# The two coarsest score levels of the first mixer: fewer stationary keys, and plain copies by ScalarE in place of masked copies by VectorE

## The chip, the cores and the metric

The kernel runs on one core of a Trainium2 chip. The metric is the device time of one execution in microseconds (us). The engines are named as in the profile: PE is TensorE's matmuls, PEld its weight loads, DVE is VectorE, ACT is ScalarE, POOL is GpSimd, SP is SyncE, which here issues nearly all DMAs.

## What is computed

A decoder trunk of two layers on 256 tokens of width 1024. Each layer is a mixer followed by a mixture of 32 experts whose weights (6 MB an expert, fp32) stream in from HBM. The first layer's mixer has two groups of four heads with a gated causal recurrence; group A (HGRN2) has 128 key channels a head, group B (GLA) has 64. The reference writes the part inside a chunk like this:

```python
b = jnp.cumsum(gc, axis=2)
rel = jnp.where(causal, b[:, :, :, None, :] - b[:, :, None, :, :], -jnp.inf)
scores = jnp.einsum('bhtd,bhsd,bhtsd->bhts', qc, kc, jnp.exp(rel))
o_intra = jnp.einsum('bhts,bhsv->bhtv', scores, vc)
```

A score of query t and key s is a sum over channels of q, k and the decay between s and t, and counts only for s up to t.

## The kernel before

**Levels.** The decay can't be taken out of the sum over channels at one stroke, so the kernel builds the scores by levels, `LEVELS = (64, 32, 16, 8, 4, 2, 1)`. At the level of half-length h the 128 tokens of a tile are cut into blocks of 2h; only pairs with the key in a block's first half and the query in its second half count. Both sides are multiplied by a decay relative to the block's middle (`gap` on DVE subtracts, `exp_level` on ACT takes exponentials, `decay` on DVE multiplies), PE multiplies them (`scores_A`, `scores_B`), and the result is put from a PSUM bank into the score matrices `SA` and `SB` in SBUF (`keep_A`, `keep_B` on DVE). Level index i is 0 for the diagonal (a multiplication with the identity), 1 to 7 for the levels, and 8 for the block that joins the two tiles of tokens. Levels of 64 and 32 tokens are i = 1 and i = 2. PE computes more products than count, so `keep` is a `copy_predicated` under a mask of the level (L1956); the masks come from HBM by way of POOL (`pool_set` 7).

**Order.** All engines run one hand-written loop over i = 3 to 8, and group B lags A by `LAG = 2` levels. In step i, DVE does `gap_A(i)`, `gap_B(i-2)`, `keep_A(i-2)`, `decay_A(i)`, `keep_B(i-4)`, `decay_B(i-2)` and `rest_step(0, 7+i)`. ACT does `exp_A(i)`, `exp_B(i-2)`, `round_step(0, 7+i)`, and in odd steps `keep(g)`, which reads a finished projection. PE does `project(6+i)` (24 matmuls of 512 columns, L868 to L870), `scores_A(i)`, `scores_B(i-2)`. The `round_step` (L1473) rounds a weight half to fp32r and `rest_step` (L1818) subtracts the rounded part; `project(7+i)` of PE's next step needs both halves, so it waits for `rest_step(0, 7+i)`. A ring of waits follows from this: `rest_step` waits for `round_step`, DVE's next `gap_A` stands behind `rest_step`, ACT's `exp_A` waits for `gap_A`, and the next `round_step` stands behind `exp_A` and `exp_B` on ACT.

**After the loop** DVE does `keep_A(7)`, the folding of router weights, `gap_B(7)`, `keep_B(5)` and `decay_B(7)`, for which PE waits in `scores_B(7)`; then follow `heads(0)` (scores times values, L1158), `scores_B(8)`, the norms, the output projection, the router and the experts. SP issues the loads of weights each time PE has finished with a buffer.

**Names of the places.** L1098 is `scores_A(1)`, L1103 `scores_A(2)` to `scores_A(7)`, L1132 all of `scores_B`, L1090 `scores_A(8)`. L1920 is `gap`, L1928 and L1929 are `decay`, L1950 and L1956 `keep`. L1397 is the helper of all activations. An fp32 matmul is two instructions in the profile.

Of the kernel before, what the change touches and what calls it, by code (L numbers as in the profile page):

```python
# [33 lines left out]
P = 128  # L34
# [23 lines left out]
LEVELS = (64, 32, 16, 8, 4, 2, 1)  # L58
# [88 lines left out]
def trunk(nc, x_in, even_w_in, even_w_out, odd_w_in, odd_w_out, gla_w_up, rglru_w_r, rglru_w_i,  # L147
# [7 lines left out]
    with ExitStack() as ctx:  # L155
# [690 lines left out]
        def _(pe):  # L846
# [192 lines left out]
            def even_mixer():  # L1039
# [29 lines left out]
                def second_halves(v, h):  # L1069
                    return v.rearrange("p (n c) -> p n c", c=2 * h)[:, :, h:]  # L1070

                def scores_A(i):
# [15 lines left out]
                    if i == len(LEVELS) + 1:  # L1088
                        for h in range(HEADS):
                            ins = pe.matmul(bank[2][:, h * P:(h + 1) * P], buf[:, h, 0:P], buf[:, h, P:2 * P], start=True, stop=True)  # L1090
                    else:
                        half = LEVELS[i - 1]
                        for a in range(TT):
                            for h in range(HEADS):
                                part, at = buf[:, h, a * P:(a + 1) * P], (a * HEADS + h) * 64
                                out = bank[0 if i % 2 else 2]
                                if half == 64:
                                    ins = pe.matmul(out[0:64, at:at + 64], part[:, 0:64], part[:, 64:P], start=True, stop=True,  # L1098
                                                    tile_position=(0, 0))
                                    continue  # L1100
                                for b in range(2):
                                    block = part[:, 64 * b:64 * b + 64]
                                    ins = pe.matmul(out[64 * b:64 * b + 64, at + 32 * b:at + 32 * b + 32], block,  # L1103
                                                    second_halves(block, half), start=True, stop=True, tile_position=(0, 64 * b))
                    ins.then_inc(scores_ready_A, 1)

                def scores_B(i):
# [13 lines left out]
                    for a in tiles:  # L1121
                        for m in range(2):
                            for parity in range(2):
# [3 lines left out]
                                if cross:  # L1127
                                    query = queries[rows, m, P:2 * P]
                                elif i:
                                    query, size = second_halves(query, LEVELS[i - 1]), 64  # L1130
                                at = (a * 2 + m) * size
                                ins = pe.matmul(bank[(1, 3)[parity] if i % 2 else 6 + parity][:, at:at + size], key, query,  # L1132
                                                start=True, stop=True)
                                if a == tiles[-1] and m == 1:
                                    ins.then_inc(scores_ready_B, 1)

# [250 lines left out]
        def _(act):  # L1387
# [87 lines left out]
            def even_mixer():  # L1475
# [46 lines left out]
                    f(dst, bank[4 + m][:, 0:T], ACT.Copy, scale=(64.0 ** -0.5, 1.0)[m // 2]).then_inc(bqk_kept, 1)  # L1522
                exp_A(2)
                round_step(0, 9)
                for i in range(3, len(LEVELS) + 2):
                    exp_A(i)
                    exp_B(i - LAG)
                    round_step(0, 7 + i)
                    if i % 2:
                        keep((i - 3) // 2)  # L1530
# [180 lines left out]
        def _(dve):  # L1711
# [178 lines left out]
            def even_mixer():  # L1890
# [69 lines left out]
                def keep_A(i):  # L1960
# [4 lines left out]
                        return  # L1965
                    dve.wait_ge(scores_ready_A, 2 + i)
                    dve.wait_ge(scores_kept_A, 1 + i)
                    if i == 1:
                        dve.wait_ge(pool_set, 7)
                    keep(i, SA[:, 0:1024], bank[0 if i % 2 else 2], scores_kept_A)  # L1970

                def keep_B(i):
                    for q in range(2):
                        dve.wait_ge(scores_ready_B, 2 * i + q + 1)
                        if i:
# [31 lines left out]
                for i in range(3, len(LEVELS) + 2):  # L2007
                    gap_A(i)
                    gap_B(i - LAG)
                    keep_A(i - 2)  # L2010
                    decay_A(i)
                    if i - LAG == 1:
                        dve.wait_ge(bqk_scaled, 2)
                    if i - LAG >= 2:
                        keep_B(i - LAG - 2)
                    decay_B(i - LAG)
                    rest_step(0, 7 + i)
# [314 lines left out]
```

## Time and profile before

| | us |
|---|---|
| median of 3 runs | 1122.97 |
| fastest, slowest | 1121.64, 1123.62 |
| the profiled execution: its own time | 1122.99 |
| the profiled execution: its span, first to last instruction | 1121.2 |
| PE busy in the span | 851.4 |
| DVE busy | 352.0 |
| ACT busy | 259.9 |

The span leaves out 1.8 us of the profiled execution's time, which lie around it; that execution stands 0.02 us from the median. The granted TensorE clock was 0.952 of full speed over the span and 1.00 in all of the first mixer. The mixer of the first layer fills about the first 150 us. Until 263 us the experts of layer 0 follow each other at PE's pace, then at the pace of the weights' DMA. Busy time is an average over these stages; the rows further down are read from the stage that the change touches.

### The profile page before, as it was taken

The page shows a single profiled execution, that of the slowest core. Times are in us where ns is not written, and L with a number is a line of the kernel's source. Part 1 is how long each engine was busy: PE and PEld are TensorE (multiplying, and loading weights), DVE is VectorE, ACT ScalarE, POOL GpSimd, SP SyncE. Part 2 cuts the span into 40 slices and gives each one's busy share as a digit, 9 for nine tenths or more (in the row PEclk, how much of TensorE's full clock was granted, in tenths as well). Part 3 has the DMA queues.
Part 4 walks back from the last instruction along what each step waited for, and adds up shares of the span by engine and source line. Part 5 has one row for each costly group of instructions (what it writes and reads, how often), then busy time and mean ns, then how long its engine had stood idle before and what let it go on. Part 6 is the DMA issues. An engine that isn't in the chain of part 4 may idle for free.

```text
span 1121.2 us, 25789 instructions
## 1 busy us (share of the span) xinstructions
PE 851.4 (76%) x10478; PEld 534.0 (48%) x10479; DVE 352.0 (31%) x835; ACT 259.9 (23%) x510; POOL 9.0 (1%) x20
## 2 busy tenths in 40 slices
PE   8999987777676666666689998777776666666665
PEld 8978964434333333333359895443333333333333
DVE  6899741112111111101138964212111111110112
ACT  7646541111100000000037653111100100000002
POOL 1000000000000000000010000000000000000000
PEclk9999999999989898989899999999988989898899
DMA  9845799999999999999999699999999999999995
GB/s 361 320 180 211 297 369 415 428 431 432 431 431 432 430 430 433 430 433 431 429 415 387 241 386 376 413 426 432 431 431 432 430 431 432 431 433 432 430 429 232
DMA packets 50190, 442.97 MB, mean 395 GB/s; under 512 B 4320, under 2 KB 5792, under 8 KB 23648
## 3 DMA queue, kind: packets, MB, share of 16 engines
q1 hardware_dynamic: 49872, 441.53, 94.3%
q8 instruction: 33, 0.54, 0.2%
q10 hardware_dynamic: 144, 0.52, 0.1%
q0 software_dynamic: 128, 0.26, 0.1%
q14 instruction: 13, 0.11, 0.0%
HBM read 441.25 MB, written 1.05 MB: 394 GB/s over the span
## 4 chain that ended last, share of the span: by engine, by line
DMA 47%; PE 37%; DVE 7%; ACT 4%; issue 3%; SPq 1%; DVEq 0%; ACTq 0%
DMA up_pairs<-in_moe_w_dram 47%; PE low_banks L1333 13%; PE low_banks L1351 4%; PE sums_of_x L868 3%; PE sums_of_x L870 3%; PE sums_of_x L869 3%; PE low_banks L1309 2%; DVE w_lo L1818 2%; PE sums_of_x L1362 1%; PE sums_of_x L1365 1%; PE low_banks L1318 1%; PE low_banks L868 1%; DVE gates L2238 1%; PE low_banks L869 1%; PE low_banks L870 1%
## 5 line engine op out<-in xcount | busy, mean ns | idle before, releaser
L1333 PE MATMUL low_banks<-up_pairs,gates 128*32 128x256 f32 x4096 | 277.3, 431 | 116.0 <-DMA up_pairs<-in_moe_w_dram 103.0
L1333 PEld LDWEIGHTS low_banks<-up_pairs,gates 128*32 128x32 f32 x4096 | 141.9, 123 | 235.8 <-DMA up_pairs<-in_moe_w_dram 112.3
L1351 PE MATMUL low_banks<-weights,gates 128*32 128x256 f32 x2016 | 122.1, 382 | 82.4 <-DVE gates L2244 51.2
L2242 DVE TENSOR_TENSOR gates<-gates,low_banks 128x128 f32<-128x128 f32 x64 | 18.4, 288 | 392.7 <-ACT gates L1397 392.7
L1351 PEld LDWEIGHTS low_banks<-weights,gates 128*32 128x32 f32 x2016 | 62.8, 109 | 141.2 <-issue 82.6
L1397 ACT ACTIVATE gates<-low_banks 128x128 f32<-128x128 f32 x64 | 17.8, 278 | 411.9 <-PE low_banks L1333 411.9
L2238 DVE TENSOR_TENSOR gates<-low_banks,vecs 128x256 f32<-128x256 f32 x64 | 27.2, 425 | 260.9 <-PE low_banks L1318 260.9
L1309 PE MATMUL low_banks<-y_T,gates 128*32 128x256 f32 x1024 | 68.5, 385 | 13.9 <-issue 9.6
L1818 DVE TENSOR_TENSOR w_lo<-weights,w_hi 128x2048 fp32r<-128x2048 f32 x28 | 64.0, 2287 | 14.7 <-ACT w_hi L1473 14.5
L1648 ACT COPY gates<-low_banks 128x256 f32<-128x256 f32 x64 | 23.8, 372 | 190.3 <-PE low_banks L1351 190.3
L1642 ACT COPY gates<-low_banks 128x256 f32<-128x256 f32 x64 | 23.8, 373 | 161.1 <-PE low_banks L1309 161.1
L1473 ACT CAST w_hi<-weights 128x2048 fp32r<-128x2048 f32 x28 | 53.4, 1908 | 17.0 <-PE sums_of_x L870 10.7
L1309 PEld LDWEIGHTS low_banks<-y_T,gates 128*32 128x32 f32 x1024 | 27.6, 109 | 49.3 <-issue 38.7
L2229 DVE TENSOR_SCALAR gates<-consts,gates,scale 128x32 f32 x128 | 32.5, 298 | 55.4 <-issue 54.8
L1365 PE MATMUL sums_of_x<-gates 32*128 32x256 f32 x512 | 36.7, 400 | 15.6 <-ACT gates L1648 15.6
L1362 PE MATMUL sums_of_x<-gates 32*128 32x256 f32 x512 | 36.7, 400 | 15.6 <-ACT gates L1648 15.6
L2234 DVE TENSOR_SCALAR gates<-consts,gates 128x128 f32 x128 | 38.3, 341 | 0.0
L1365 PEld LDWEIGHTS sums_of_x<-gates 32*128 32x128 f32 x512 | 23.1, 184 | 31.7 <-ACT gates L1648 31.0
L1362 PEld LDWEIGHTS sums_of_x<-gates 32*128 32x128 f32 x512 | 23.1, 184 | 31.7 <-ACT gates L1648 31.0
L868 PE MATMUL sums_of_x<-y_hi,w_hi 128*128 128x256 f32 x128 | 36.8, 288 | 0.2
L869 PE MATMUL sums_of_x<-y_lo,w_hi 128*128 128x256 f32 x128 | 36.2, 283 | 0.0
L870 PE MATMUL sums_of_x<-y_hi,w_lo 128*128 128x256 f32 x128 | 36.2, 283 | 0.0
(307 smaller groups left out, 1092.0 us busy)
## 6 DMA issues: line engine op xcount, KB each, us to landing
up_pairs<-in_moe_w_dram SPq DMA_DIRECT2D x114, 2048.0 KB, 33.3
weights<-in_moe_w_dram SPq DMA_DIRECT2D x58, 2048.0 KB, 39.2
up_pairs<-in_moe_w_dram SPq DMA_DIRECT2D x24, 1024.0 KB, 10.6
weights<-in_even_w_in_dram SPq DMA_DIRECT2D x5, 2048.0 KB, 10.0
weights<-in_moe_w_dram SPq DMA_DIRECT2D x8, 1024.0 KB, 22.6
weights<-in_odd_w_in_dram SPq DMA_DIRECT2D x4, 2048.0 KB, 20.6
up_pairs<-in_moe_w_dram SPq DMA_DIRECT2D x8, 512.0 KB, 8.1
weights<-in_even_w_in_dram SPq DMA_DIRECT2D x3, 1024.0 KB, 10.4
```

The lines of the kernel that those rows point to most:

```text
L868: pe.matmul(dst, a_hi, b_hi, start=start, stop=False, skip_group_check=shared)
L869: pe.matmul(dst, a_hi, b_lo, start=False, stop=False, skip_group_check=shared)
L870: return pe.matmul(dst, a_lo, b_hi, start=False, stop=stop, skip_group_check=shared)
L1309: ins = pe.matmul(bank[0][PASS * q:PASS * (q + 1), 0:T], pick[:, a, :], kept[:, a, q * T:(q + 1) * T], start=(a == 0), stop=(a == TT - 1), ...
L1333: ins = pe.matmul(bank[2][PASS * j:PASS * (j + 1), 0:T], got_T[:, k % 2, k // 2, :], up[:, k, :, j * P:(j + 1) * P], start=(k == 0), stop= ...
L1351: ins = pe.matmul(bank[3][PASS * q:PASS * (q + 1), T:2 * T], hid_T[:, c, :], rows_of_c[:, q * T:(q + 1) * T], start=(c == 0), stop=(c == Q ...
L1362: ins = pe.matmul(dst, y_tok[rows, part], spread_T[rows, :], start=False, stop=True, tile_position=(PASS * q, 0), skip_group_check=True)
L1365: ins = pe.matmul(dst, spread_T[rows, part], y_tok[rows, :], start=False, stop=True, tile_position=(PASS * q, 0), skip_group_check=True)
L1473: act.copy(hi, raw_w).then_inc(hi_set.sem, splits_of(l, i))
L1818: tt(lo, raw_w, hi.bitcast(F32), ALU.subtract).then_inc(lo_set.sem, splits_of(l, i))
L2234: ts(spread[:, a, :].rearrange("p (q s) -> p q s", q=Q), numbers.unsqueeze(1).to_broadcast([P, Q, PASS]), place[:, a, bass.ds(e, 1)], gate ...
L2238: tt(got_T[:, :, :, :], bank[1][:, 0:T].rearrange("p (s q t) -> p s q t", s=2, q=Q), w.rearrange("p (q s) -> p s q", s=2).unsqueeze(3).to_ ...
```

## The change

For levels i = 1 and i = 2 three things change. (1) PE: in group B, `scores_B(1)` takes 64 keys as stationary columns in place of 128, and `scores_B(2)` becomes two matmuls a tile of tokens, each with 32 keys and 32 queries (32 instructions in place of 16); in group A, `scores_A(2)` takes 32 keys in place of 64, in the same number of instructions. Every product of these levels now counts, so no mask is needed. (2) The four copies `keep_A(1)`, `keep_A(2)`, `keep_B(1)`, `keep_B(2)` (six `copy_predicated` instructions) leave DVE. (3) ACT gets `copy_A` behind `exp_A` in steps 3 and 4, and `copy_B` behind `exp_B` in steps 5 and 6: one copy of 512 elements a partition for `copy_A(1)`, two of 256 for `copy_A(2)`, two of 256 for `copy_B(1)`, and four of 128 for `copy_B(2)`. They stand ahead of `round_step` in ACT's order, and they wait for the same counts of `scores_ready` and `scores_kept` as the DVE copies did. DVE's wait for the masks moves from `keep_A(1)` to `keep_B(0)`.

```diff
--- before.py
+++ after.py
@@ -1098,9 +1098,10 @@
                                     ins = pe.matmul(out[0:64, at:at + 64], part[:, 0:64], part[:, 64:P], start=True, stop=True,
                                                     tile_position=(0, 0))
                                     continue
+                                keys_of = 32 if half == 32 else 64
                                 for b in range(2):
-                                    block = part[:, 64 * b:64 * b + 64]
-                                    ins = pe.matmul(out[64 * b:64 * b + 64, at + 32 * b:at + 32 * b + 32], block,
+                                    block, rows = part[:, 64 * b:64 * b + 64], slice(64 * b, 64 * b + keys_of)
+                                    ins = pe.matmul(out[rows, at + 32 * b:at + 32 * b + 32], block[:, 0:keys_of],
                                                     second_halves(block, half), start=True, stop=True, tile_position=(0, 64 * b))
                     ins.then_inc(scores_ready_A, 1)
 
@@ -1127,10 +1128,22 @@
                                 if cross:
                                     query = queries[rows, m, P:2 * P]
                                 elif i:
-                                    query, size = second_halves(query, LEVELS[i - 1]), 64
+                                    size = 64
                                 at = (a * 2 + m) * size
-                                ins = pe.matmul(bank[(1, 3)[parity] if i % 2 else 6 + parity][:, at:at + size], key, query,
-                                                start=True, stop=True)
+                                out = bank[(1, 3)[parity] if i % 2 else 6 + parity]
+                                if i == 1:
+                                    ins = pe.matmul(out[0:64, at:at + 64], key[:, 0:64], query[:, 64:P], start=True, stop=True,
+                                                    tile_position=(64 * parity, 0))
+                                elif i == 2:
+                                    for b in range(2):
+                                        first = 64 * b
+                                        ins = pe.matmul(out[first:first + 32, at + 32 * b:at + 32 * b + 32], key[:, first:first + 32],
+                                                        query[:, first + 32:first + 64], start=True, stop=True,
+                                                        tile_position=(64 * parity, first))
+                                else:
+                                    if i and not cross:
+                                        query = second_halves(query, LEVELS[i - 1])
+                                    ins = pe.matmul(out[:, at:at + size], key, query, start=True, stop=True)
                                 if a == tiles[-1] and m == 1:
                                     ins.then_inc(scores_ready_B, 1)
 
@@ -1522,9 +1535,38 @@
                     f(dst, bank[4 + m][:, 0:T], ACT.Copy, scale=(64.0 ** -0.5, 1.0)[m // 2]).then_inc(bqk_kept, 1)
                 exp_A(2)
                 round_step(0, 9)
+                def copy_level(i, dst, src, kept):
+
+                    n = dst.shape[1] // P
+                    dst, src = dst.rearrange("p (n t) -> p n t", t=P), src[:, 0:n * 64].rearrange("p (n t) -> p n t", t=64)
+                    if i == 1:
+                        ins = act.copy(dst[0:64, :, 64:P], src[0:64, :, :])
+                    else:
+                        for b in range(2):
+                            rows = slice(64 * b, 64 * b + 32)
+                            ins = act.copy(dst[rows, :, 64 * b + 32:64 * b + 64], src[rows, :, 32 * b:32 * b + 32])
+                    ins.then_inc(kept, 1)
+
+                def copy_A(i):
+
+                    act.wait_ge(scores_ready_A, 2 + i)
+                    act.wait_ge(scores_kept_A, 1 + i)
+                    copy_level(i, SA[:, 0:1024], bank[0 if i % 2 else 2], scores_kept_A)
+
+                def copy_B(i):
+
+                    for q in range(2):
+                        act.wait_ge(scores_ready_B, 2 * i + q + 1)
+                        act.wait_ge(scores_kept_B, 2 * (i - 1) + q + 1)
+                        copy_level(i, SB[:, q * 768:q * 768 + 512], bank[(1, 3)[q] if i % 2 else 6 + q], scores_kept_B)
+
                 for i in range(3, len(LEVELS) + 2):
                     exp_A(i)
+                    if i - 2 <= 2:
+                        copy_A(i - 2)
                     exp_B(i - LAG)
+                    if 1 <= i - LAG - 2 <= 2:
+                        copy_B(i - LAG - 2)
                     round_step(0, 7 + i)
                     if i % 2:
                         keep((i - 3) // 2)
@@ -1965,11 +2007,11 @@
                         return
                     dve.wait_ge(scores_ready_A, 2 + i)
                     dve.wait_ge(scores_kept_A, 1 + i)
-                    if i == 1:
+                    keep(i, SA[:, 0:1024], bank[0 if i % 2 else 2], scores_kept_A)
+
+                def keep_B(i):
+                    if i == 0:
                         dve.wait_ge(pool_set, 7)
-                    keep(i, SA[:, 0:1024], bank[0 if i % 2 else 2], scores_kept_A)
-
-                def keep_B(i):
                     for q in range(2):
                         dve.wait_ge(scores_ready_B, 2 * i + q + 1)
                         if i:
@@ -2007,11 +2049,12 @@
                 for i in range(3, len(LEVELS) + 2):
                     gap_A(i)
                     gap_B(i - LAG)
-                    keep_A(i - 2)
+                    if i - 2 > 2:
+                        keep_A(i - 2)
                     decay_A(i)
                     if i - LAG == 1:
                         dve.wait_ge(bqk_scaled, 2)
-                    if i - LAG >= 2:
+                    if i - LAG == 2 or i - LAG - 2 > 2:
                         keep_B(i - LAG - 2)
                     decay_B(i - LAG)
                     rest_step(0, 7 + i)
```

## Rows read from the trace of the kernel before

**Rows 1.** The page, part 4: what the chain that ended last is made of.

```profile
DMA 47%; PE 37%; DVE 7%; ACT 4%; issue 3%; SPq 1%; DVEq 0%; ACTq 0%
```

**Rows 2.** Window: us, PE, PEld, DVE, ACT, POOL busy (instructions), PE clock, DMA, GB/s.

```profile
70.00:80.00 10.00, 10.00 (x84) 8.22 (x83) 9.99 (x17) 5.85 (x8) 0.00 (x0) 1.00 0.35 136
```

**Rows 3.** Windows where the first experts start, same columns.

```profile
160.00:165.00 5.00, 3.79 (x68) 1.98 (x60) 1.71 (x6) 0.28 (x1) 0.00 (x0) 1.00 0.82 282
165.00:170.00 5.00, 3.84 (x52) 2.10 (x56) 0.42 (x1) 1.09 (x3) 0.00 (x0) 1.00 1.01 424
```

**Rows 4.** DVE timeline: start us, busy us, instruction [idle before it <- releaser].

```profile
65.34 2.29 DVE L1818 TENSOR_TENSOR w_lo<-weights,w_hi 128x2048 fp32r<-128x2048 f32 x1 [0.45 <-ACT w_hi L1473]
67.55 1.22 DVE L1920 TENSOR_TENSOR y_T<-weights 128x1024 f32<-128x1024 f32 x1
...
69.29 0.74 DVE L1956 COPY_PREDICATED weights<-masks,low_banks 128x512 f32<-128x512 uint8 x1
...
73.07 2.28 DVE L1818 TENSOR_TENSOR w_lo<-weights,w_hi 128x2048 fp32r<-128x2048 f32 x1
...
78.95 0.77 DVE L1956 COPY_PREDICATED weights<-masks,low_banks 128x256 f32<-128x256 uint8 x2
...
80.29 2.28 DVE L1818 TENSOR_TENSOR w_lo<-weights,w_hi 128x2048 fp32r<-128x2048 f32 x1
...
87.55 2.28 DVE L1818 TENSOR_TENSOR w_lo<-weights,w_hi 128x2048 fp32r<-128x2048 f32 x1
...
98.22 1.30 DVE L1956 COPY_PREDICATED weights<-masks,low_banks 128x512 f32<-128x512 uint8 x1
99.85 0.69 DVE L1928 TENSOR_TENSOR y_T<-y_T,weights 128x512 f32<-128x512 f32 x1 [0.33 <-ACT y_T L1397]
...
104.60 1.30 DVE L1956 COPY_PREDICATED weights<-masks,low_banks 128x512 f32<-128x512 uint8 x1
105.69 0.85 DVE L1853 TENSOR_TENSOR vecs<-vecs 128x288 f32<-128x288 f32 x2
```

**Rows 5.** ACT (ScalarE) in order of time, same columns.

```profile
68.80 1.77 ACT L1397 ACTIVATE y_T<-y_T 128x512 f32<-128x512 f32 x4 [1.14 <-DVE y_T L1920]
...
78.19 1.92 ACT L1473 CAST w_hi<-weights 128x2048 fp32r<-128x2048 f32 x1
...
85.48 1.90 ACT L1473 CAST w_hi<-weights 128x2048 fp32r<-128x2048 f32 x1
...
115.07 0.65 ACT L1554 COPY weights<-sums_of_x 128x256 f32<-128x256 f32 x2 [0.27 <-PE sums_of_x L1132]
```

**Rows 6.** The chain that ended last, 30 to 160 us: start, us, what.

```profile
97.52 0.85 ACT gates L1397 x2
...
98.67 1.15 ACT y_T L1397 x2
...
110.13 2.88 PE low_banks L1158 x24
```

**Rows 7.** PE in order of time, same columns as rows 4.

```profile
60.62 0.50 PE L868 MATMUL sums_of_x<-w_hi,act_hi 128*128 128x512 f32 x1 [0.86 <-DVE w_lo L1818]
...
66.29 1.12 PE L1103 MATMUL low_banks<-weights 128*64 128x32 f32 x32
67.34 1.11 PE L1132 MATMUL low_banks<-gates 64*128 64x64 f32 x16
68.38 0.50 PE L868 MATMUL sums_of_x<-w_hi,act_hi 128*128 128x512 f32 x1
...
109.02 1.11 PE L1132 MATMUL low_banks<-gates 64*128 64x64 f32 x16 [0.25 <-DVE gates L1929]
```

**Rows 8.** ACT groups by form: shapes xcount | busy us, mean ns.

```profile
L1554 ACT COPY weights<-sums_of_x 128x256 f32<-128x256 f32 x2 | 0.6, 376 | 0.3 <-PE sums_of_x L1132 0.3
...
L1536 ACT COPY weights<-low_banks 128x512 f32<-128x512 f32 x1 | 0.6, 563 | 0.0
```

**Rows 9.** The page, part 5: the ACT group of 128 elements out of PSUM.

```profile
L1397 ACT ACTIVATE gates<-low_banks 128x128 f32<-128x128 f32 x64 | 17.8, 278 | 411.9 <-PE low_banks L1333 411.9
```

More of the change, by code:

```diff
@@ L1967, in keep_A @@
                     dve.wait_ge(scores_kept_A, 1 + i)
-                    if i == 1:
-                        dve.wait_ge(pool_set, 7)
                     keep(i, SA[:, 0:1024], bank[0 if i % 2 else 2], scores_kept_A)
                 def keep_B(i):
+                    if i == 0:
+                        dve.wait_ge(pool_set, 7)
                     for q in range(2):
```

## The prediction

> **What bounds the kernel now.** I read first what the chain that ended last is made of [rows 1]: 47% is the weights' DMA and 37% PE, with 7% DVE and 4% ACT. So a change in the first mixer counts only if it moves the point from which the weights flow without a hole. The windows at the start of the experts show that point [rows 3]: from 160 to 165 us the DMA share is 0.82 at 282 GB/s, in the next 5 us it is 1.01 at 424 GB/s. That hole ends when PE is done with the first expert's buffers and SP may issue again. From there on the bytes and the rate are fixed. If the mixer ends later or earlier by some time, the hole's end moves by as much, and so does the end of the kernel. I take this passage as one to one.
>
> Inside the mixer the window from 70 to 80 us [rows 2] shows PE busy 10.00 of 10 us, DVE 9.99, ACT 5.85, and the DMA at 136 GB/s. PE and DVE both look full there, and ACT looks like the engine with room. The busy share doesn't decide, though; the waits do, and they have to be followed step by step [rows 4, 5, 7]. In steps 4 to 7 neither DVE nor PE has an idle time in its timeline. PE's turn takes 7.78 us and DVE's about 7.25, so DVE runs ahead of PE. After step 8 this turns round: `scores_B(7)` at 109.02 us waited 0.25 us for DVE's `decay_B(7)` [rows 7], and behind it the chain goes on over `heads(0)` at 110.13 [rows 6]. So what counts in the end is when DVE comes to `decay_B(7)`.
>
> DVE's own pace hangs on the ring of `gap_A`, `exp_A`, `exp_B`, `round_step`, `rest_step`. I compare at each `rest_step` when ACT had the rounded half ready. In step 3 DVE sat idle 0.45 us for it (65.34) [rows 4]. In step 5 `round_step` ran from 78.19 for 1.92 us, to 80.11, and `rest_step` began at 80.29: ACT had 0.18 us to spare. In step 6 it ran from 85.48 for 1.90, to 87.38, against 87.55: 0.17 us to spare [rows 4, 5]. ACT's 4 us of idle time in each turn lie behind `round_step`, while DVE subtracts and makes the next gap; the copies are put ahead of it. That is the heart of the forecast: ACT is idle, but not there.
>
> **The price of a copy on ACT.** A copy of 512 elements out of PSUM takes 0.563 us and one of 256 takes 0.376 [rows 8]; two of 256 back to back took 0.65 together [rows 5], so the second adds 0.27. An instruction in a row thus adds about 0.10 less than its duration: 0.46 for 512 elements and 0.27 for 256. For 128 elements the nearest row has 0.278 [rows 9]; less 0.10 that is 0.18, and by the step from 512 to 256 (0.19 for 256 elements, 0.10 for 128) it would be 0.17. I take 0.17. Rows of 64 or 32 partitions are not in the trace; I take them like 128 ones. So `copy_A(1)` costs 0.46, `copy_A(2)` 0.54, `copy_B(1)` 0.54, `copy_B(2)` 4 x 0.17 = 0.68. From above, each copy at its full duration, and the short ones at that of 256 elements: 0.56, 0.75, 0.75, 1.50. From below nothing speaks for less than the increments; I let 0.3 off their sum.
>
> The Trainium skill (ScalarE: Activation LUTs, What ACT_TABLE_LOAD costs) gives 186 ns plus 0.833 ns an element for an activation without pointer operands, less 93 ns back to back; the rows' 563 and 376 ns are a little below its 613 and 399. By it the copies would add 0.52, 0.61, 0.61 and 0.80 us, and the sum below would end 0.25 us later.
>
> **Step by step.**
>
> Step 3. `copy_A(1)` stands between `exp_A(3)` and `exp_B(1)`. DVE already waits for `round_step` here, so `rest_step(0, 10)` comes later by all of 0.46 us. The `keep_A(1)` taken from DVE ran while DVE would have waited for `exp_A(3)` anyway. Lateness 0.46.
>
> Step 4. `keep_A(2)` ran from 69.29 for 0.74 us, to 70.03 [rows 4]. `exp_A(4)` began at 68.80 [rows 5] and two activations of 512 take 1.15 [rows 6], to 69.95, and `decay_A(4)` needs both. So taking away `keep_A(2)` frees 0.08 us at most; I count nothing. On ACT the four exponentials end at 70.57, then 1.90 of rounding makes 72.47, and `rest_step` began at 73.07 [rows 4]: 0.60 spare, which hides the 0.54 of `copy_A(2)`. It is near the edge; at its upper price it would add some 0.15. Lateness stays 0.46.
>
> Step 5. `keep_B(1)` (0.77) is gone from DVE, but `copy_B(1)` puts 0.54 ahead of `round_step`, which had 0.18 spare: +0.36. Lateness 0.82. The 0.67 us that DVE gets back it spends waiting.
>
> Step 6. `copy_B(2)`, 0.68 against 0.17 spare: +0.51. Lateness 1.33.
>
> Step 7 has no copies any more, `keep_B(3)` is on DVE as before: both engines move together. Lateness 1.33.
>
> Step 8. `exp_A(8)` did not wait for DVE but for ACT itself: `keep(2)` came at 97.52, when PE had finished a projection, and `exp_A(8)` only at 98.67 [rows 6]. DVE's `keep_A(6)` (98.22) was over before it: `decay_A(8)` at 99.85 waited 0.33 us [rows 4]. The same instruction with nothing to wait for behind it, at 104.60, lets the next begin at 105.69, 1.09 later [rows 4]; so DVE could have begun `decay_A(8)` at 99.31, and 0.54 us of lateness vanish here. 1.33 - 0.54 = 0.79. From there to `decay_B(7)` DVE goes without a hole, so `scores_B(7)` begins 0.79 us later than at 109.02.
>
> PE. `scores_A(2)` loads fewer columns, but soon behind it PE waited 0.86 us for `rest_step(0, 9)` (60.62) [rows 7], which the change doesn't move: nothing gained. `scores_B(1)`: 16 instructions from 67.34 to 68.38, 65 ns each; with 64 stationary columns like L1103, whose 32 took 1.05 us (66.29 to 67.34) [rows 7], 33 ns each: 0.52 less. `scores_B(2)`: 32 in place of 16 at 33 ns each, 1.05 for 1.04: nothing (bounds: half of it, and 32 at 65 ns, 1.04 more). But `project(10)` behind `scores_B(1)` needs `rest_step(0, 10)`, now over at 65.34 + 0.46 + 2.29 = 68.09 against 68.38 [rows 4, 7]. So of 0.52 us some 0.25 to 0.30 are left. PE then reaches `scores_B(7)` at 109.02 - 0.25 - 0.3 = 108.5, and waits there over a microsecond for DVE. PE's gain is given back whole; it could even lose 1.0 us and nothing would be seen.
>
> Waits for counts: the scores that ACT copies are ready long before (they are read two steps after PE made them), and who waits for the copies (`scores_A(3)`, `keep_A(3)`, `scores_B(3)`, `keep_B(3)`) comes microseconds later. The DMA issues that follow PE's steps move by tenths. I count nothing for either.
>
> Sum: +0.46 + 0 + 0.36 + 0.51 - 0.54 = +0.79 us on a span of 1121.2, which makes 1122.0, and with the 1.8 us around it 1123.8. The profiled execution stands at the median, so the median goes from 1122.97 to 1123.8, 0.07% slower. The measurement can tell about 0.2%, 2.25 us, from no change, so this counts as no change.
>
> **The rivals.**
>
> Copies dear. If no copy overlaps the next instruction and those of 32 partitions cost like the longer ones, the terms are 0.56, 0.15, 0.57 and 1.33, less 0.54: +2.1 us, 1125.1. Against it: two copies of 256 took 0.65 and not 0.75. Above some 0.45 us for a short copy this would be a slower kernel.
>
> Copies hidden (a gain). If the copies slipped into ACT's idle time, or cost next to nothing, the ring would be shorter by the spare of steps 5 and 6, 0.35 us, and PE's 0.25 to 0.3 us would come through `keep(2)`: -0.3 us, 1122.7. For it: ACT is busy only 5.85 of 10 us [rows 2]. Against it: 0.18 and 0.17 us to spare. Even if all four masked copies (3.0 us of DVE time) had been on the path, the end would be 1119.9.
>
> PE tiles dear (slower). `scores_B(1)` and `scores_B(2)` now switch between tiles of 64 x 64 and 64 x 32, 48 instructions. If these don't run side by side but take turns, each at twice the 65 ns of L1132, they take 6.2 us in place of 2.1: PE comes to `scores_B(7)` 4.1 us later less the 0.25 it waited, +3.9, 1126.9. It decides once the 48 cost over 95 ns each. Against it: L1103 switches column tiles at 33 ns. The Trainium skill (TensorEngine Tiling (Array Packing), Key Properties) says that a change of tiling mode drains TensorE. The modes changed three times a step before and do so after, so the rule adds nothing unless a move between tiles of one mode counts too, and then this rival comes true; no row here shows a 64 x 32 tile.
>
> **How the numbers follow.** The forecast, +0.3 to +1.4, has 0.60. Copies hidden, or some 0.3 to 1 us won, 0.18. Copies dear 0.12, about a third of it over 2.25 us. PE tiles dear 0.04. Something I have not seen, 0.06, to both sides. The likeliest case alone gives 1123.3 to 1124.4; the range, with a run's own spread of 1 us, is 1122.0 to 1125.3. Faster by over 0.2%: 0.05. Within 0.2%: 0.85. Slower: 0.10.
>
> **What the profile after would show.** `rest_step` of steps 4 to 7 waits for ACT's `round_step`, by name, where DVE had no idle time before; DVE's busy time falls by about 3 us and its idle time grows by more than that. `round_step` begins at about 78.2 + 1.0 in step 5. `scores_B(1)` takes about 0.53 us, `scores_B(2)` about 1.05. `scores_B(7)` waits for DVE over 1 us and begins near 109.8. All that follows keeps its lengths. I am wrong if DVE does not wait for ACT in steps 5 and 6, if the lateness is caught up by more than 0.54 us in step 8, or if the experts' first hole in the DMA doesn't move with the mixer's end.

## The result and the profile after

The changed kernel took 1125.47 us in the median of 12 runs (1123.15 to 1128.35) against 1122.75 of the kernel before in 12 runs (1120.72 to 1124.69): the ratio is 1.0027, with a 95% interval of 1.0018 to 1.0037. It is slower, by 2.0 to 4.2 us. The prediction was 1123.8 us, no change; 1125.47 lies 0.17 us above its range.

The profiled execution of the changed kernel is its slowest one, with a time of 1128.35 us and a span of 1126.5. So I compare stretches, not spans. The two profiles also differ by 0.75 us before the change acts at all: the last `rest_step` ahead of step 3 began at 58.28 us before and at 59.03 after. That much is taken off all differences below.

First the chain that ended last, in part 4 of the page after:

```profile
DMA 47%; PE 33%; DVE 9%; ACT 5%; issue 4%; SPq 1%; DVEq 0%; ACTq 0%
```

Against [rows 1] PE gave 4% of the span to DVE, ACT and "issue" (time in which an engine waited for nothing that the profile shows). Where they took it, the DVE timeline after shows, with the columns of [rows 4]:

```profile
59.03 2.29 DVE L1860 TENSOR_TENSOR w_lo<-weights,w_hi 128x2048 fp32r<-128x2048 f32 x1
...
66.57 2.29 DVE L1860 TENSOR_TENSOR w_lo<-weights,w_hi 128x2048 fp32r<-128x2048 f32 x1 [0.93 <-ACT w_hi L1486]
...
74.39 2.29 DVE L1860 TENSOR_TENSOR w_lo<-weights,w_hi 128x2048 fp32r<-128x2048 f32 x1
...
82.16 2.29 DVE L1860 TENSOR_TENSOR w_lo<-weights,w_hi 128x2048 fp32r<-128x2048 f32 x1 [1.13 <-ACT w_hi L1486]
...
90.40 2.29 DVE L1860 TENSOR_TENSOR w_lo<-weights,w_hi 128x2048 fp32r<-128x2048 f32 x1 [1.54 <-ACT w_hi L1486]
...
102.21 0.73 DVE L1970 TENSOR_TENSOR y_T<-y_T,weights 128x512 f32<-128x512 f32 x1
...
106.99 1.29 DVE L1998 COPY_PREDICATED weights<-masks,low_banks 128x512 f32<-128x512 uint8 x1
...
110.92 0.42 DVE L1971 TENSOR_TENSOR gates<-gates,weights 128x256 f32<-128x256 f32 x1
```

`rest_step` (L1860 now, L1818 before) waits for ACT in steps 3, 5 and 6: 0.93, 1.13 and 1.54 us, where in [rows 4] only step 3 had a wait, of 0.45. Against [rows 4] and less the 0.75 us, the four of them come late by 66.57 - 65.34 - 0.75 = 0.48, 0.57, 1.12 and 2.10 us in steps 3 to 6. In step 8 `decay_A(8)` at 102.21 is late by 1.61: 0.49 is gained there, and its wait for ACT has vanished.

What ACT did, with the same columns:

```profile
63.55 0.57 ACT L1543 COPY weights<-low_banks 64x512 f32<-64x512 f32 x1
...
71.09 0.72 ACT L1547 COPY weights<-low_banks 32x256 f32<-32x256 f32 x2
...
78.93 0.72 ACT L1410 ACTIVATE gates<-gates 128x256 f32<-128x256 f32 x2
79.68 0.63 ACT L1543 COPY weights<-low_banks 64x256 f32<-64x256 f32 x2
80.21 1.92 ACT L1486 CAST w_hi<-weights 128x2048 fp32r<-128x2048 f32 x1
...
85.62 1.85 ACT L1410 ACTIVATE y_T<-y_T 128x512 f32<-128x512 f32 x4 [1.80 <-DVE y_T L1962]
87.38 1.05 ACT L1547 COPY weights<-sums_of_x 32x128 f32<-32x128 f32 x4
88.46 1.92 ACT L1486 CAST w_hi<-weights 128x2048 fp32r<-128x2048 f32 x1
```

The copies are L1543 and L1547, `round_step` is L1486 (L1473 in [rows 5]). One copy of 512 elements ahead of the next instruction cost 0.46 us (63.55 to the exponentials at 64.01). The two of 256 on 32 partitions took 0.74 (71.09 to the exponentials at 71.83), the two of 256 on 64 partitions 0.53 (79.68 to `round_step` at 80.21), and the four of 128 took 1.08 (87.38 to 88.46): `round_step` begins only when the last of the four is over. The lengths of single copies in this list of one line's instructions (duration in ns least, median, greatest; first and last start):

```profile
L1547 ACT COPY weights<-sums_of_x x4: 238/256/258, 87.4 to 88.2; 32x128 f32<-32x128 f32 x4
L1547 ACT COPY weights<-low_banks x2: 346/355/364, 71.1 to 71.4; 32x256 f32<-32x256 f32 x2
```

PE in the same stretch, and TensorE's clock:

```profile
68.10 0.68 PE L1135 MATMUL low_banks<-gates 64*64 64x64 f32 x16
```

```profile
75.71 0.46 PE L1140 MATMUL sums_of_x<-y_T 64*32 64x32 f32 x32
76.74 0.50 PE L868 MATMUL sums_of_x<-w_hi,act_hi 128*128 128x512 f32 x1 [0.57 <-DVE w_lo L1860]
```

```profile
111.39 1.12 PE L1146 MATMUL low_banks<-gates 64*128 64x64 f32 x16 [1.62 <-DVE gates L1971]
112.44 4.52 PE L1171 MATMUL low_banks<-tok,weights 128*128 128x128 f32 x24
```

```profile
108.00:112.00 4.00, 2.38 (x20) 1.71 (x20) 3.82 (x11) 1.62 (x5) 0.00 (x0) 1.00 1.00 336
112.00:116.00 4.00, 4.00 (x27) 3.92 (x26) 3.35 (x7) 2.51 (x5) 0.00 (x0) 0.57 0.95 398
116.00:120.00 4.00, 4.00 (x28) 3.16 (x27) 1.60 (x6) 1.77 (x5) 0.00 (x0) 1.00 0.16 58
```

The last three of these lines are windows, with the columns of [rows 2]. `scores_B(1)` (L1135) and `scores_B(2)` (L1140) are short: 0.68 us with its tail in place of 1.11, and 0.46 in place of 1.11. The time doesn't come through: at 76.74 the projection waits 0.57 us for `rest_step`. Then `scores_B(7)` begins at 111.39, having waited 1.62 us where [rows 7] has 0.25; it is 1.62 us late. Up to here the forecast has the right mechanism and half the size. What it doesn't have at all is the next row. `heads(0)` (L1171) takes 4.52 us where the same 24 instructions took 2.94. In the kernel before:

```profile
110.06 2.94 PE L1158 MATMUL low_banks<-tok,weights 128*128 128x128 f32 x24
```

```profile
108.00:112.00 4.00, 3.75 (x37) 3.21 (x36) 3.85 (x10) 3.28 (x7) 0.00 (x0) 1.00 0.88 373
```

The windows tell why: the granted clock (last column but two) was 1.00 until 112 us and 0.57 of full speed from 112 to 116, so part of that window ran at 1.2 GHz in place of 2.4. PE had been busy 2.38 of the 4 us before that (second column); in the kernel before it was busy 3.75 of the same 4 us and kept the full clock.

### The profile page after: what moved, and what is told of

Its sections match the earlier page's. It is cut to its first block, busy times and chain, and to the rows that moved or that the text cites. A ratio compares the mean times of both kernels' runs of the same rounds, so it can differ in the third digit from the quotient of the medians.

```text
span 1126.5 us, 25825 instructions
## 1 busy us (share of the span) xinstructions
PE 854.6 (76%) x10494; PEld 536.1 (48%) x10495; DVE 349.5 (31%) x829; ACT 263.0 (23%) x519; POOL 8.0 (1%) x20
## 3 DMA queue, kind: packets, MB, share of 16 engines
HBM read 441.25 MB, written 1.05 MB: 393 GB/s over the span
## 4 chain that ended last, share of the span: by engine, by line
DMA 47%; PE 33%; DVE 9%; ACT 5%; issue 4%; SPq 1%; DVEq 0%; ACTq 0%
DMA up_pairs<-in_moe_w_dram 47%; PE low_banks L1346 13%; PE low_banks L1364 4%; DVE w_lo L1860 2%; PE low_banks L1322 2%; PE sums_of_x L868 2%; PE sums_of_x L870 2%; PE sums_of_x L869 2%; ACT w_hi L1486 1%; PE sums_of_x L1375 1%; PE sums_of_x L1378 1%; PE low_banks L1331 1%; PE low_banks L868 1%; DVE gates L2281 1%; PE low_banks L870 1%
## 5 line engine op out<-in xcount | busy, mean ns | idle before, releaser
L1860 DVE TENSOR_TENSOR w_lo<-weights,w_hi 128x2048 fp32r<-128x2048 f32 x28 | 64.6, 2306 | 17.6 <-ACT w_hi L1486 17.4
L1486 ACT CAST w_hi<-weights 128x2048 fp32r<-128x2048 f32 x28 | 53.5, 1911 | 16.9 <-PE sums_of_x L870 10.6
```

The source lines that it names most:

```text
L1486: act.copy(hi, raw_w).then_inc(hi_set.sem, splits_of(l, i))
L1860: tt(lo, raw_w, hi.bitcast(F32), ALU.subtract).then_inc(lo_set.sem, splits_of(l, i))
```

## The experiments

All were timed against the kernel before on the same chip, in interleaved runs, but for four single executions near the end that only show a profile and one time.

**The PE part alone.** The copies are undone in the changed kernel, and DVE copies under masks as before:

```diff
                     exp_A(i)
-                    if i - 2 <= 2:
-                        copy_A(i - 2)
                     exp_B(i - LAG)
-                    if 1 <= i - LAG - 2 <= 2:
-                        copy_B(i - LAG - 2)
...
-                    if i - 2 > 2:
-                        keep_A(i - 2)
+                    keep_A(i - 2)
...
-                    if i - LAG == 2 or i - LAG - 2 > 2:
+                    if i - LAG >= 2:
                         keep_B(i - LAG - 2)
```

> Only the PE part: 64 and 32 stationary keys as in the changed kernel, the four masked copies stay on VectorE and nothing is added to ScalarE. Theory of the ring (ScalarE's copies ahead of round_step make it late): no loss, since rest_step comes when it did before; 0 to 0.5 us faster than before, scores_B(7) waits about 0.5 us at most, heads(0) takes 2.9 us. Theory of dear tiles: as slow as the changed kernel, 2.5 us or more above before.

Measured: ratio 0.9997 (0.9988 to 1.0006). `scores_B(7)` waited 0.53 us and `heads(0)` took 2.94. So the rival of dear tiles is out. A gain can't be told in the times either. The profile shows a small one: this execution is 0.59 us late before the change acts (its last `rest_step` ahead of step 3 began at 58.87 us), and less that, `keep(2)` begins 0.78 us earlier than before (97.33 against 97.52), `decay_A(8)` no longer waits for ACT, and `scores_B(7)`, at 109.12, is 0.49 us earlier.

**The copies alone.** PE's matmuls as before:

```diff
-                                keys_of = 32 if half == 32 else 64
+                                keys_of = 64
...
-                                if i == 1:
-                                    ins = pe.matmul(out[0:64, at:at + 64], key[:, 0:64], query[:, 64:P], start=True, stop=True,
...
+                                ins = pe.matmul(out[:, at:at + size], key, query, start=True, stop=True)
```

> Only the move of the copies to ScalarE, ahead of round_step as in the changed kernel; PE's matmuls as before. Theory of the ring: the whole loss is here, 2 to 3 us slower than before, rest_step later by 0.5, 0.6, 1.1 and 2.1 us in steps 3 to 6, and the clock falls in heads(0) if PE waits long enough. Theory of dear tiles: like before, within 0.5 us.

Measured: ratio 1.0024 (1.0015 to 1.0033), the whole loss. `rest_step` in steps 5 and 6 waited for ACT as long as in the changed kernel:

```profile
58.42 2.29 DVE L1850 TENSOR_TENSOR w_lo<-weights,w_hi 128x2048 fp32r<-128x2048 f32 x1
...
81.54 2.29 DVE L1850 TENSOR_TENSOR w_lo<-weights,w_hi 128x2048 fp32r<-128x2048 f32 x1 [1.12 <-ACT w_hi L1476]
...
89.77 2.29 DVE L1850 TENSOR_TENSOR w_lo<-weights,w_hi 128x2048 fp32r<-128x2048 f32 x1 [1.54 <-ACT w_hi L1476]
```

`scores_B(7)` waited 1.59 us and was 1.59 us late. In this profile `heads(0)` took 2.94 us, with the clock at 1.00: here the clock did not fall, which my theory left open and the median of 1125.35 did not suggest. The windows around it, to be set beside those of the changed kernel:

```profile
108.00:112.00 4.00, 2.41 (x23) 1.78 (x22) 3.82 (x10) 2.14 (x6) 0.00 (x0) 1.00 0.87 352
112.00:116.00 4.00, 4.00 (x30) 3.52 (x29) 3.10 (x7) 2.38 (x4) 0.00 (x0) 1.00 0.90 374
```

**The copies behind `round_step`.** The only edit to the changed kernel:

```diff
                     exp_A(i)
-                    if i - 2 <= 2:
-                        copy_A(i - 2)
                     exp_B(i - LAG)
-                    if 1 <= i - LAG - 2 <= 2:
-                        copy_B(i - LAG - 2)
                     round_step(0, 7 + i)
+                    if i - 2 <= 2:
+                        copy_A(i - 2)
+                    if 1 <= i - LAG - 2 <= 2:
+                        copy_B(i - LAG - 2)
```

> The changed kernel with ScalarE's copies moved from ahead of round_step to behind it, into its idle time; nothing else changes. Theory of the ring: the lateness is gone, rest_step in steps 5 and 6 no longer waits 1.1 and 1.5 us, scores_B(7) waits under 0.5 us, heads(0) stays at 2.9 us; 0.3 to 1 us faster than before. A rival, that ScalarE's or PSUM's load as such slows the engines: still 2 us slower than before.

Measured: ratio 0.9994 (0.9983 to 1.0006). The same copies by the same engine, two places later, and the loss is gone. The waits of `rest_step` in steps 5 and 6 fell to 0.45 and 0.44 us:

```profile
59.32 2.29 DVE L1860 TENSOR_TENSOR w_lo<-weights,w_hi 128x2048 fp32r<-128x2048 f32 x1
...
66.38 2.29 DVE L1860 TENSOR_TENSOR w_lo<-weights,w_hi 128x2048 fp32r<-128x2048 f32 x1 [0.45 <-ACT w_hi L1486]
...
81.19 2.29 DVE L1860 TENSOR_TENSOR w_lo<-weights,w_hi 128x2048 fp32r<-128x2048 f32 x1 [0.45 <-ACT w_hi L1486]
...
88.33 2.29 DVE L1860 TENSOR_TENSOR w_lo<-weights,w_hi 128x2048 fp32r<-128x2048 f32 x1 [0.44 <-ACT w_hi L1486]
```

Less the 1.04 us by which this execution was late before step 3 (59.32 against 58.28), `rest_step` comes 0.14 and 0.26 us earlier in steps 5 and 6 than in the kernel before, and `scores_B(7)` 0.75 us earlier, with a wait of 0.27. So neither ScalarE's load nor the reading of PSUM costs anything that can be measured; the place in the order does. The gain I hoped for is in this profile, but in the times it can't be told from nothing.

**Group A's and group B's copies apart.** The changed kernel with the B lines of the first diff above undone, so that ScalarE copies for A alone:

```diff
-                    if 1 <= i - LAG - 2 <= 2:
-                        copy_B(i - LAG - 2)
...
-                    if i - LAG == 2 or i - LAG - 2 > 2:
+                    if i - LAG >= 2:
                         keep_B(i - LAG - 2)
```

and with its A lines undone, so that ScalarE copies for B alone:

```diff
-                    if i - 2 <= 2:
-                        copy_A(i - 2)
...
-                    if i - 2 > 2:
-                        keep_A(i - 2)
+                    keep_A(i - 2)
```

> Group A's copies on ScalarE as in the changed kernel, group B's back on VectorE, PE's part as changed. Theory of the ring: rest_step late by 0.5 us from step 3 and by 0.1 more from step 4, and step 8 takes it all away again: scores_B(7) where it was before, no clock fall; within 1 us of before.

> The other way round: group B's copies on ScalarE, group A's on VectorE. Theory of the ring: rest_step late by 0.5 us in step 5 and by 1.5 from step 6 on, less 0.5 in step 8: scores_B(7) about 1.0 us late, with a wait near 1.5 us, so a clock fall may come or not; 1 to 2.6 us slower than before. A rival that each copy costs the same wherever it stands: A's three copies as dear as half of B's six.

Measured: ratios 0.9998 (0.9987 to 1.0008) and 1.0025 (1.0013 to 1.0038). With A's copies `rest_step` waited 0.93 us in step 3 and `scores_B(7)` 0.50. With B's it waited 0.98 and 1.55 us in steps 5 and 6 and `scores_B(7)` 1.59. Each less the lateness of its own execution before step 3, `scores_B(7)` is 0.09 us late with A's copies and 0.89 with B's. The three copies of A are all but free, the six of B make the loss. That speaks against an even price for each copy, and it fits the ring: A's lateness is 0.57 us by step 4 and B's 1.38 by step 6, and step 8 takes 0.49 of either; both together are 2.10 late by step 6 and 1.61 behind step 8. A wait of PE is not yet its lateness: with B's copies the wait is as long as in the changed kernel, but part of it comes from PE being early. B's loss by the ratio, 2.8 us (1.5 to 4.3), is more than 0.89 us and a fall of the clock in some executions would make, though its interval holds that sum.

**A lateness without copies.** The kernel before, with tiny memsets on DVE between `keep_A(7)` and the foldings; 12 of them, and in the second kernel 24:

```diff
                 keep_A(len(LEVELS))
+                for _ in range(12):
+                    link(dve.memset(sp[:, 7, :], 0.0))
                 for l in range(2):
```

> The kernel before, with 12 tiny memsets of an unused place on VectorE, each waited for, between keep_A(7) and the folding of the router weights: 1.2 to 2.4 us of pure lateness of decay_B(7), with no work added to ScalarE and PE untouched; the trace tells the dose. Theory one (lateness passes one to one): slower by the dose. Theory two (the lateness of the first mixer is made larger later on, since the changed kernel lost 2.7 us on a lateness of 1.6): slower by 1.5 to 2 times the dose. Theory three (a load on ScalarE costs something that the timeline of the first mixer doesn't show): slower by the dose at most here.

> The same with 24 memsets, twice the dose. Theory one: slower by twice as much as delay_short, plus about 1.6 us in executions in which the clock falls in heads(0), since PE waits over 2 us for decay_B(7). Theory two: 1.5 to 2 times the dose.

Measured: ratios 1.0026 (1.0014 to 1.0037) and 1.0052 (1.0038 to 1.0066), that is 2.9 and 5.8 us, for waits of 1.90 and 3.45 us in front of `scores_B(7)` against 0.25. The doses are thus about 1.65 and 3.2 us, and both kernels lost 1.8 times as much. The profiles show more than the dose inside `heads(0)` again, here that of the longer delay:

```profile
113.03 1.11 PE L1132 MATMUL low_banks<-gates 64*128 64x64 f32 x16 [3.45 <-DVE gates L1929]
114.06 4.57 PE L1158 MATMUL low_banks<-tok,weights 128*128 128x128 f32 x24
```

```profile
112.00:114.00 2.00, 0.97 (x16) 0.97 (x16) 1.85 (x6) 1.30 (x4) 0.00 (x0) 1.00 0.90 383
114.00:116.00 2.00, 2.00 (x14) 1.94 (x11) 2.00 (x5) 1.57 (x4) 0.00 (x0) 0.58 1.01 414
116.00:118.00 2.00, 2.00 (x12) 2.00 (x12) 0.98 (x2) 0.57 (x1) 0.00 (x0) 0.57 0.16 64
118.00:120.00 2.00, 2.00 (x14) 1.47 (x12) 0.69 (x1) 0.60 (x1) 0.00 (x0) 1.00 0.00 0
```

ScalarE has no added work here and PE's matmuls are untouched, and the clock falls all the same, to a mean of 0.58 and 0.57 in two windows of 2 us, behind a wait. In the profile of the shorter delay it was 0.50 from 112 to 118 us; `scores_B(7)` took 1.77 us in place of 1.11 and the 24 instructions 5.49.

**The wait filled.** Matmuls of zeros into a free bank while PE waits, 8 pairs in the changed kernel, then 7, and 15 in the kernel with the long delay:

```diff
                 by_token(0, 15, (4, 5), chunks=((0, 2), (0, 0)))
+                pe.wait_ge(scores_kept_A, 2 + len(LEVELS))
+                keep_warm(8, 0)
                 scores_B(len(LEVELS) + 1 - LAG + 1)
```

> The changed kernel with 8 pairs of zero matmuls into bank 0 between the first half of the last projection and scores_B(7), about 1.8 us, behind the wait for keep_A(7). Theory that the rest of the loss is the clock gate: the lateness of scores_B(7) stays at 1.0 us or a little more, but heads(0) takes 2.9 us and not 4.5; about 1.5 us faster than the changed kernel, 1 to 1.5 above before. Rival, that heads(0) takes long for another reason: heads(0) 4.5 us, as slow as the changed kernel.

> The kernel warm with 7 in place of 8 pairs of zero matmuls. If the clock fall makes up the rest of the loss: clock full in heads(0), 1.6 to 2 us slower than before. If warm's 3.5 us repeat (3 us or more), something else than the lateness and the clock in heads(0) takes 1 us or more.

> delay_long (3.1 us of pure lateness on VectorE, 5.8 us slower than before) with 15 pairs of zero matmuls in PE's wait. If the clock fall makes up the rest: 3 to 3.6 us slower than before. If lateness is made larger later on: 5 us or more, like delay_long.

In all three profiles the clock stayed at 1.00 and `heads(0)` took 2.94 us:

```profile
108.98 3.45 PE L1031 MATMUL low_banks<-zeros 128*128 128x256 bf16 x30
112.61 1.11 PE L1132 MATMUL low_banks<-gates 64*128 64x64 f32 x16 [0.17 <-DVE gates L1931]
113.65 2.94 PE L1160 MATMUL low_banks<-tok,weights 128*128 128x128 f32 x24
```

The long delay lost 3.4 us (ratio 1.0030, 1.0019 to 1.0042) in place of 5.8 (1.0038 to 1.0066): about the dose of 3.2. The two intervals still touch, and the profiles can price the clock's part of the difference only at 1.63 us, the longer `heads(0)`. In the changed kernel the answer is less clean: with 8 pairs the ratio was 1.0031 (1.0020 to 1.0042, 7 runs), a miss, as slow as without. With 7 pairs it was 1.0015 (1.0003 to 1.0026, 12 runs), 1.7 us as expected, but the median of these runs lies 2.9 us above that of the kernel before. Why the first gave nothing I can't say; its interval reaches down to 2.2 us, and its profiled execution was below its median. The times of the changed kernel thus don't show what filling the wait gives back; that the clock stays up is seen in three profiles, which chance alone (at 5 falls in 8, the count below) would give once in 19 times.

**How often the clock falls.** The changed kernel was timed again, and then the changed kernel and the copies alone each ran two more times alone, with one profiled execution each.

> The changed kernel once more, unchanged, on the chip of these runs. 2.2 to 3.5 us slower than before. If the fall of the clock in heads(0) is an accident of one execution, this profile may show heads(0) at 2.9 us; if it belongs to the change, 4.5 us again.

> The changed kernel, one more profile. If the fall of the clock goes with its wait of 1.6 us, heads(0) takes about 4.5 us again, as in both profiles so far; if it is an accident, some show 2.9 us.

> As after_look1: a further profile of the changed kernel, heads(0) at 4.5 us or at 2.9 us.

> copies_only once more. Its wait is as long as the changed kernel's (1.59 us) and its median as high, but its one profile showed heads(0) at 2.9 us. If the clock falls in a part of the executions, 4.5 us should turn up in some of these; if never, the loss of copies_only above its lateness has another cause.

> As copies_look1: a further profile, heads(0) at 4.5 us in some.

The changed kernel again: ratio 1.0024 (1.0012 to 1.0035), with the medians only 1.8 us apart. The rows of `heads(0)`, first of the changed kernel's three further profiles, then of the two of the copies alone:

```profile
112.05 4.57 PE L1171 MATMUL low_banks<-tok,weights 128*128 128x128 f32 x24
```

```profile
111.92 4.57 PE L1171 MATMUL low_banks<-tok,weights 128*128 128x128 f32 x24
```

```profile
112.14 2.94 PE L1171 MATMUL low_banks<-tok,weights 128*128 128x128 f32 x24
```

```profile
112.83 4.57 PE L1161 MATMUL low_banks<-tok,weights 128*128 128x128 f32 x24
```

```profile
112.30 4.57 PE L1161 MATMUL low_banks<-tok,weights 128*128 128x128 f32 x24
```

With the first profiles that makes 3 falls in 4 executions of the changed kernel and 2 in 3 of the copies alone, and none in the one of B's copies: 5 in 8, all with waits of 1.59 to 1.63 us. Each adds 4.57 - 2.94 = 1.63 us (1.58 in the first profile). No profile with a wait of 0.53 us or less, or with the wait filled, had one (the kernel before, the PE part alone, the copies behind `round_step`, the same with the foldings moved, A's copies alone, and the three with a filled wait).

**What becomes of the lateness behind the mixer.** The router's first instruction on DVE, in the kernel before and in the changed one:

```profile
150.34 0.42 DVE L2187 SCALAR_TENSOR_TENSOR gates<-low_banks,scale,vecs 128x36 f32<-128x36 f32 x2
```

```profile
154.31 0.42 DVE L2230 SCALAR_TENSOR_TENSOR gates<-low_banks,scale,vecs 128x36 f32<-128x36 f32 x2
```

It is late by 154.31 - 150.34 - 0.75 = 3.22 us: the 1.62 of `scores_B(7)` and the 1.6 of the clock, and nothing else. In the five profiles of the changed kernel and the copies alone in which the clock fell, it is 3.18 to 3.24 us late, in the two in which it did not 1.61 and 1.63. The hole in the DMA ahead of the experts moves with it, from the first of these windows (before) to the second (changed):

```profile
160.00:162.00 2.00, 1.85 (x36) 0.85 (x28) 0.00 (x0) 0.08 (x1) 0.00 (x0) 1.00 0.65 139
```

```profile
164.00:166.00 2.00, 1.82 (x36) 0.82 (x28) 0.00 (x0) 0.11 (x1) 0.00 (x0) 1.00 0.66 156
```

From the router's start to the end of the execution the kernel before took 1122.99 - 150.34 = 972.65 us. In the 17 other profiles this was 969.95 to 974.39, on average the same, and without a trend in the lateness (a straight line through all 18 gives 0.07 us more for each us late, with a standard error of 0.16). So lateness of the first mixer is neither absorbed nor made larger; what scatters is the rest, by 1.1 us (one standard deviation) from execution to execution.

**A version that beats both.** With the copies behind `round_step`, DVE is idle 0.45 us in steps 5 and 6. The two foldings of router weights (L1853, 105.69 in [rows 4]) stand on DVE ahead of `gap_B(7)`, on the way to `decay_B(7)`, and fit into these holes:

```diff
                     decay_B(i - LAG)
+                    if i in (5, 6):
+                        fold(i - 5)
                     rest_step(0, 7 + i)
                 keep_A(len(LEVELS))
-                for l in range(2):
-                    fold(l)
```

> The copies behind round_step, and the two foldings of router weights (0.42 us each) moved from ahead of gap_B(7) into steps 5 and 6 ahead of rest_step, where VectorE waited 0.45 us each for ScalarE. Theory of the ring: rest_step comes no later, decay_B(7) 0.8 us earlier, scores_B(7) no longer waits for VectorE (0.27 to 0.5 us before); 0.3 to 0.6 us faster than behind_round, about 1 us faster than the kernel before. Rival (PE is the bound by then): like behind_round.

Measured: ratio 0.9989 (0.9979 to 0.9999), 0.1 to 2.4 us faster than the kernel before. In the profile `rest_step` no longer waits in steps 5 and 6, and `scores_B(7)` follows at once:

```profile
107.91 1.11 PE L1146 MATMUL low_banks<-gates 64*128 64x64 f32 x16
108.95 2.94 PE L1171 MATMUL low_banks<-tok,weights 128*128 128x128 f32 x24
```

## Why the prediction was wrong, point by point

**The bound and the ring: right.** DVE's way to `decay_B(7)` sets the end of the mixer, and the copies make it late because they stand ahead of `round_step`. Shown by the copies alone (whole loss), the copies two places later (no loss), and by group: 0.09 us late with A's copies, 0.89 with B's. One sign was off: `rest_step` was to wait for ACT in steps 4 to 7, and it waited in steps 3, 5 and 6.

**Step 3: right.** 0.46 us foretold, 0.48 found.

**Step 4: nearly.** Nothing foretold; `copy_A(2)` took 0.72 us and not 0.54, more than the 0.60 us to spare: 0.09. (To spare were 0.70: `round_step` began at 70.48 us in the kernel before, not at 70.57 when the exponentials ended, and its 1.89 us end at 72.37.)

**Step 5: too small.** 0.36 foretold, 0.55 found. Two copies of 256 elements behind the exponentials cost more than two increments of 0.27: they began only when the exponentials were over (78.93 + 0.72 = 79.65, first copy at 79.68). Between themselves they overlapped as priced, and the next instruction began 0.53 behind the first. From the exponentials to `round_step` went 1.28 us against 0.61 before, 0.67 for the pair.

**Step 6: the worst term.** 0.51 foretold, 0.98 found. I priced a copy of 128 elements at 0.17 us, the duration less an overlap of 0.10. They took 0.26 each and stood end to end, 1.05 in all, and nothing overlapped the `round_step` behind them, 1.08 behind the first. I had a higher price in hand, the full 0.278 of [rows 9], and chose the lower value.

**Step 8: right.** 0.54 us to be absorbed, 0.49 found.

So the lateness of `scores_B(7)` was 0.48 + 0.09 + 0.55 + 0.98 - 0.49 = 1.61 us where the sum said 0.79: the mechanism held and two of its terms were mis-sized. By themselves they would have left the time inside the range: 1122.97 + 1.61 = 1124.6.

**"All that follows keeps its lengths": this step failed.** The sum has no term for it. I wrote that PE waits at `scores_B(7)` over a microsecond and that it could lose time there unseen, and asked only what the wait delays, not what it does to PE. Behind a wait of 1.6 us the clock fell in 5 of 8 profiled executions, and `heads(0)` took 1.63 us longer. On average that is about 1.0 us; with the 1.6 of lateness it makes 2.6. The ratios say 3.0 (1.0027) and 2.7 (1.0024), the medians 2.7 and 1.8. The share of 5 in 8 rests on few executions, so this sum is rough. Ahead of the fall PE had been busy 2.38 of 4 us, against 3.75 of the same 4 us in the kernel before, where the clock stayed. The Trainium skill (TensorE: Matmul & The Clock Gate, Part 1: The HAM clock gate) says that how busy PE is decides the clock that it is given; by that rule, the traces agree in that no fall came where PE waited little or its wait was filled. What PE did in these 4 us doesn't tell the executions apart, though: three kept the clock after 2.40, 2.41 and 2.41 us busy, and five lost it after 2.37 to 2.41.

**One to one up to the end: right.** The hole in the DMA moved with the mixer's end, and from the router on the profiles show no trend with lateness. With the clock kept up, 3.2 us of lateness cost 3.4 us (2.1 to 4.7).

**PE's saving given back: right here, not in general.** In the changed kernel PE waits it away. In the PE part alone, part of it came through `keep(2)`: `scores_B(7)` 0.49 us earlier, too little for the times to tell (0.9997). The 32 matmuls of `scores_B(2)` took 0.46 us and not the 1.05 I had priced.

**The range** reached up to copies at full price with a clock that doesn't move. The right size of the copies and the clock's 1.0 us together make 1125.6, above it.

## What to carry to other kernels

An engine with 40% idle time may have none of it where a new instruction is put: follow the ring of waits and ask behind which instruction the idle time lies; moving the same copies behind `round_step` took the ratio from 1.0027 (1.0024 in the repeat) to 0.9994, which is 3.4 to 3.7 us. Small instructions are to be priced at their full duration, each, unless a row shows short ones overlapping. And where an edit lets PE wait longer, ask what its clock does behind the wait: matmuls of zeros in the wait kept it up in three profiles of three, but in the changed kernel no saving of time is shown for them.

## What the hardware showed that I had not expected

TensorE's clock fell in some executions and not in others of one program, behind a wait of the same 1.6 us (5 of 8), and it also fell behind waits of 1.90 and 3.45 us. What decides between executions I haven't found. A matmul instruction on a 64 x 32 tile is very cheap side by side with its neighbours: the 32 of `scores_B(2)` were over in 0.46 us with the last one's tail, where 16 instructions with 128 stationary columns took 1.11.
